# X's blocks turned by VectorE at two of the five levels of a recurrence's triangular inverse

**Profile.** The page is one execution under the profiler, slowest core; times in us unless marked ns, Lnnn a source line. Parts: engine busy times, 40 slices in busy tenths (PEclk is TensorE's granted clock), DMA queues, the critical chain, the costliest instruction groups (busy, mean ns, idle before and its releaser), DMA issues.

```text
span 3026.3 us, 57743 instructions
## 1 busy us (share of the span) xinstructions
PE 2764.5 (91%) x25062; PEld 1843.3 (61%) x25062; DVE 1139.1 (38%) x1685; ACT 941.4 (31%) x1575; POOL 177.7 (6%) x231
## 2 busy tenths in 40 slices
PE   8999999999998999999999989899999998766766
PEld 6877877878777878865333323345888874423322
DVE  4545655545455565442000001433555524000001
ACT  4435554434446545432110000203434321100000
POOL 0002000000002000000000000002323210000000
PEclk9999999999999999999999999899999998978777
DMA  7474235565663355534999999812000027999998
GB/s 260 172 285 158 98 142 185 188 272 191 235 230 112 126 184 203 188 120 171 401 422 421 421 421 420 340 63 75 10 16 10 10 76 307 398 421 421 418 421 333
DMA packets 101400, 707.11 MB, mean 234 GB/s; under 512 B 11780, under 2 KB 12548, under 8 KB 18224
## 3 DMA queue, kind: packets, MB, share of 16 engines
q1 hardware_dynamic: 90864, 657.17, 55.2%
q10 hardware_dynamic: 9648, 43.91, 3.8%
q0 software_dynamic: 656, 2.52, 0.2%
HBM read 702.47 MB, written 1.07 MB: 232 GB/s over the span
## 4 chain that ended last, share of the span: by engine, by line
PE 70%; DMA 19%; DVE 5%; ACT 4%; issue 1%; SPq 0%; POOL 0%; ACTq 0%; POOLq 0%; DVEq 0%
DMA weight_ring<-in_stream 19%; PE banks L2040 9%; PE banks L650 7%; PE banks L652 7%; PE banks L651 7%; PE banks L1870 3%; PE banks L2405 3%; PE banks L1017 3%; PE banks L1019 2%; PE banks L1018 2%; PE banks L2451 2%; PE banks L2826 2%; PE banks L2824 2%; PE banks L2836 2%; ACT front L1281 1%; PE banks L1177 1%
## 5 line engine op out<-in xcount | busy, mean ns | idle before, releaser
L2040 PE MATMUL banks<-weight_ring,scratch 128*32 128x256 f32 (+1 forms) x4304 | 564.8, 504 | 151.9 <-DMA weight_ring<-in_stream 150.1
L2040 PEld LDWEIGHTS banks<-weight_ring,scratch 128*32 128x32 f32 (+1 forms) x4304 | 184.8, 128 | 511.5 <-DMA weight_ring<-in_stream 262.0
L647 DVE TENSOR_TENSOR split_high<-weight_ring,split_high 128x1024 fp32r<-128x1024 f32 x198 | 242.2, 1229 | 256.1 <-ACT split_high L642 255.2
L642 ACT CAST split_high<-weight_ring 128x1024 fp32r<-128x1024 f32 x198 | 206.9, 1052 | 286.6 <-PE banks L652 224.0
L2191 DVE TENSOR_TENSOR scratch<-scratch,banks 128x512 f32<-128x512 f32 (+1 forms) x32 | 17.7, 555 | 575.1 <-PE banks L2040 575.1
L1369 DVE TENSOR_TENSOR split_high<-weight_ring,split_high 128x1024 fp32r<-128x1024 f32 x128 | 161.3, 1269 | 160.4 <-ACT split_high L1266 160.3
L650 PE MATMUL banks<-split_high,features_low 128*128 128x512 f32 x480 | 189.8, 395 | 0.0
L652 PE MATMUL banks<-split_high,features_high 128*128 128x512 f32 x480 | 187.1, 390 | 0.0
L651 PE MATMUL banks<-split_high,features_high 128*128 128x512 f32 x480 | 186.8, 389 | 0.0
L1266 ACT CAST split_high<-weight_ring 128x1024 fp32r<-128x1024 f32 x128 | 133.4, 1049 | 164.9 <-PE banks L1019 158.9
L3199 ACT COPY scratch<-banks 128x256 f32<-128x256 f32 (+1 forms) x192 | 95.4, 517 | 242.5 <-PE banks L2826 179.1
(11 more groups left out here) (423 smaller groups left out, 4682.0 us busy)
## 6 DMA issues: line engine op xcount, KB each, us to landing
weight_ring<-in_stream SPq DMA_DIRECT2D x624, 1024.0 KB, 10.7
scratch<-in_kept ACTq DMA_DIRECT2D x20, 1024.0 KB, 10.0
scratch<-in_pair_rows ACTq DMA_DIRECT2D x8, 448.0 KB, 3.8
scratch<-in_kept ACTq DMA_DIRECT2D x6, 512.0 KB, 6.1
scratch<-in_lora ACTq DMA_DIRECT2D x2, 1536.0 KB, 17.7
front<-in_gain_rows ACTq DMA_DIRECT2D x5, 512.0 KB, 3.9
bias<-bias_rows POOLq DMA_DIRECT2D x1, 2304.0 KB, 13.8
scratch<-in_routing ACTq DMA_DIRECT2D x1, 1040.5 KB, 5.1
```

The lines of the kernel that those rows point to most:

```text
L642: act.copy(split[i % 4][0], source(i)).then_inc(*self.rounded.up())
L647: dve.tensor_tensor(lo, source(i), hi.bitcast(F32), ALU.subtract).then_inc(*self.rest.up())
L2040: last = pe.matmul(self.psum[q * M:(q + 1) * M, (GATE, UP, DOWN)[part], 0:W], left, w[j][:, q * W:(q + 1) * W], start=(k == 0), stop=(k == ...
```

**Old kernel.**

| | before |
|---|---|
| median of 3 runs | 3024.91 us (3022.34 to 3027.74) |
| profiled execution | 3028.55 us, span 3026.3 us |
| recurrence's levels (L2824, first and last start) | 2092.9 to 2483.8 us |
| TensorE busy in six windows of 50 us from 2100 | 48.1, 47.5, 48.3, 50.0, 49.6, 47.7 us |
| VectorE busy in the same | 26.2, 26.4, 26.8, 28.8, 27.7, 25.2 us |
| ScalarE busy in the same | 21.9, 20.1, 20.0, 21.1, 21.6, 17.6 us |
| TensorE transposes of X (L2826), 2100 to 2560 | 312, busy 52.6 us |
| TensorE idle with nothing to wait for (issue), 2130 to 2480 | 4.6 us before L2824, 4.2 before L2880, 2.9 before L2836 |

**Computes.**

```python
def wkv_scan(r, decay, k, v, a_vec, b_vec, s0, reverse):
    def step(s, inp):
        r_t, w_t, k_t, v_t, a_t, b_t = inp
        sa = jnp.einsum('bhvk,bhk->bhv', s, a_t)
        s = s * w_t[:, :, None, :] + sa[..., None] * b_t[:, :, None, :] + v_t[..., None] * k_t[:, :, None, :]
        return s, jnp.einsum('bhvk,bhk->bhv', s, r_t)
    xs = tuple(jnp.swapaxes(t, 0, 1) for t in (r, decay, k, v, a_vec, b_vec))
    s_final, ys = lax.scan(step, s0, xs, reverse=reverse)
    return jnp.swapaxes(ys, 0, 1), s_final
```

**Patch.** At levels 1 and 5, TensorE no longer transposes X and ScalarE no longer saves its transpose. VectorE turns X's 32x32 blocks in place of them, with three transposes: one for the chunks that stay in their row half, two that take the others across the halves. At level 5 it takes only the 32 columns that dx uses. Z's matmuls write to the other halves and banks at these levels, and dx reads accordingly. The turn of level 5 follows place(l, 4) in VectorE's order, that of level 1 (of the unit whose levels begin in the next stage) follows place(l, 5). Levels 2, 3 and 4 stay as they are.

```diff
@@ -2668,6 +2668,8 @@
         Bt.append(A[:, self.MOD + U:self.MOD + 2 * U])
         ZX = take(2 * U)
         Z, XT = (ZX[:, o:o + n].rearrange("p (b c) -> p b c", b=2) for o, n in ((0, U // 2), (U // 2, U)))
+        XC = XT.rearrange("p g (t c) -> p g t c", t=4)
+        crossed, turned_by_pe = [n for n in range(1, 6) if n in (1, 5)], [n for n in range(1, 6) if n not in (1, 5)]
         GW = take(2 * U).rearrange("p (h t c) -> p h t c", h=2, t=4)
         MT = take(U).rearrange("p (c t k) -> p c t k", c=2, t=4)
         Sbd = tiles(take(4 * P), 4)
@@ -2692,9 +2694,9 @@
              "w_logits a_logits sums_incl sums_excl sums_all turned_a turned_b turned_k turned_r scored_ab scored_kr "
              "summed_lak z_ready dx_ready gw_ready mtkv_ready ht_begun ht_ready stepped y_ready").split())
         (w_added, a_added, kd_ready, b_ready, kt_ready, bt_ready, at_ready, rt_ready, x_begun, lak_masked, lr_masked,
-         x_placed, ht_saved, state_ready, y_saved, bon_summed, bonus_added) = map(sem, (
+         x_placed, x_turned, ht_saved, state_ready, y_saved, bon_summed, bonus_added) = map(sem, (
              "w_added a_added kd_ready b_ready kt_ready bt_ready at_ready rt_ready x_begun lak_masked lr_masked "
-             "x_placed ht_saved state_ready y_saved bon_summed bonus_added").split())
+             "x_placed x_turned ht_saved state_ready y_saved bon_summed bonus_added").split())
         (w_tanh, a_tanh, pinv_ready, pin_ready, pex_ready, pc_ready, a_saved, b_saved, k_saved, r_saved, lab_saved,
          lakv_saved, x_saved, z_saved, gw_saved, mt_saved) = map(sem, (
              "w_tanh a_tanh pinv_ready pin_ready pex_ready pc_ready a_saved b_saved k_saved r_saved lab_saved "
@@ -2820,21 +2822,29 @@
                     pe.wait_ge(x_placed.sem, 5 * u + n - 1)
                 for t in range(4):
                     for h, c in quads:
-                        out = self.psum[half(h ^ c), LB + c, 32 * t:32 * t + 32].rearrange("p (a j) -> p a j", j=2 ** n)
-                        pe.matmul(out, Lab[d][half(c), h ^ c, t, :], side(X[d][half(c), h ^ c, t, :], n, 1 - d), start=True, stop=True)
-                for t in range(4):
+                        g = h ^ c
+                        to, bank = (g ^ c, LB + g) if n in crossed else (g, LB + c)
+                        out = self.psum[half(to), bank, 32 * t:32 * t + 32].rearrange("p (a j) -> p a j", j=2 ** n)
+                        last = pe.matmul(out, Lab[d][half(c), g, t, :], side(X[d][half(c), g, t, :], n, 1 - d), start=True, stop=True)
+                for t in range(0 if n in crossed else 4):
                     last = pe.transpose(self.psum[:, LB + t // 2, 256 + t % 2 * P:256 + (t % 2 + 1) * P], X_rows[d][:, cols(t)], ident[:, :])
                 last.then_inc(*z_ready.up())
 
             def dx(u, n):
                 pe.wait_ge(z_saved.sem, 5 * u + n)
-                pe.wait_ge(x_saved.sem, 5 * u + n)
+                if n in crossed:
+                    pe.wait_ge(x_turned.sem, len(crossed) * u + crossed.index(n) + 1)
+                else:
+                    pe.wait_ge(x_saved.sem, len(turned_by_pe) * u + turned_by_pe.index(n) + 1)
                 for t in range(4):
                     for h, c in quads:
-                        q = h ^ c
+                        g = h ^ c
                         at_ = t % 2 * P + c * HD
-                        last = pe.matmul(self.psum[half(c), LB + q, P + 32 * t:P + 32 * t + 32], XT[half(q), t // 2, at_:at_ + HD],
-                                         Z[half(q), c, 32 * t:32 * t + 32], start=True, stop=True)
+                        if n in crossed:
+                            xt, zs = XC[half(g ^ c), g, t, :], Z[half(g ^ c), g, 32 * t:32 * t + 32]
+                        else:
+                            xt, zs = XT[half(g), t // 2, at_:at_ + HD], Z[half(g), c, 32 * t:32 * t + 32]
+                        last = pe.matmul(self.psum[half(c), LB + g, P + 32 * t:P + 32 * t + 32], xt, zs, start=True, stop=True)
                 last.then_inc(*dx_ready.up())
 
             def gw(u):
@@ -3062,6 +3072,17 @@
                                                self.psum[:, LB + g, P:2 * P].rearrange("p (t a j) -> p t a j", t=4, j=2 ** n))
                 last.then_inc(*x_placed.up())
 
+            def turn_x(u, n):
+                d = u % 2
+                if n == 1:
+                    dve.wait_ge(x_begun.sem, u + 1)
+                else:
+                    dve.wait_ge(x_placed.sem, 5 * u + n - 1)
+                at_ = slice(32 * d, 32 * d + 32) if n == 5 else slice(0, HD)
+                dve.transpose(XC[:, 0, :, at_], X[d][:, 0, :, at_])
+                dve.transpose(XC[half(1), 1, :, at_], X[d][half(0), 1, :, at_])
+                dve.transpose(XC[half(0), 1, :, at_], X[d][half(1), 1, :, at_]).then_inc(*x_turned.up())
+
             def keys(u):
                 dve.wait_ge(a_tanh.sem, u + 1)
                 dve.wait_ge(t1_ready.sem, u // 2 + 1)
@@ -3168,6 +3189,7 @@
                     state(b, 2)
                 if l is not None:
                     place(l, 4)
+                    turn_x(l, 5)
                 if g is not None:
                     decay_a(g)
                 if b is not None:
@@ -3177,6 +3199,8 @@
                     begin_x(f)
                 if l is not None:
                     place(l, 5)
+                if f is not None:
+                    turn_x(f, 1)
                 if b is not None:
                     state(b, 5)
                 if g is not None:
@@ -3223,7 +3247,8 @@
             def save_z(u, n):
                 d = u % 2
                 copy(Z, self.psum[:, LB:LB + 2, 0:P], z_ready, 5 * u + n, z_saved)
-                act.copy(side(XT, n, d), side(self.psum[:, LB:LB + 2, 256:512], n, d)).then_inc(*x_saved.up())
+                if n in turned_by_pe:
+                    act.copy(side(XT, n, d), side(self.psum[:, LB:LB + 2, 256:512], n, d)).then_inc(*x_saved.up())
 
             def save_r(u):
                 if u >= 2:

```

**After the run.** The kernel now needs 0.92% more time.

The changed kernel takes 3051.86 us (median of 5 runs, 3045.54 to 3058.93) against 3025.38 us before in the same comparison: ratio 1.0092, 95% interval 1.0071 to 1.0113, so 26.5 us slower. The profiled execution has a span of 3054.7 us.

What follows compares the result with a forecast made beforehand. TensorE sets the recurrence's pace; the 19 us of removed transposes is spent waiting for VectorE, and 12 to 14 us more is lost over 15 stages, less some pauses: +10 us, 3035 us, range 3013 to 3046 us.

Steps and rivals of the forecast that it cites:

- That TensorE's saving is not kept: Levels 1 and 5: each 0.59 us of removed transposes, 19 us in all, is spent waiting for VectorE's later states.
- The turns' price: VectorE's three transposes per level, ahead of a state: 0.24 us each for 128 columns, 0.7 us at level 5, 1.0 at level 1.
- The loss per stage: Beyond the spent saving, output matmuls come some 0.5 us later at level 5, 0.4 at level 1; 12 to 14 us over 15 stages.
- That pauses of TensorE's own take some back: In the recurrence, TensorE's issue pauses, about 12 us in all, may take back some of the 12 to 14 us lost.

**Why the prediction had the right direction and the wrong size.**

In what follows, place n is VectorE's writing of level n into X, and states 1 to 6 are VectorE's part of the chain of states: TensorE's step n needs state n - 1, GpSimd's spread follows the later states, and an output matmul (y_state) follows each spread. z and dx are a level's two groups of matmuls, z(5) and dx(5) those of level 5, and gw is the first use of the finished X.

**The main cause.** VectorE's turns stand in its in-order queue directly ahead of states that TensorE's steps need. TensorE's steps waited 0.7 us in all for states before and 23.3 us after (2100 to 2500 us). With the same turns moved behind those states the kernel took 3019.63 us instead of 3051.86, slightly faster than before (ratio 0.9984, 0.9971 to 0.9998).

**That TensorE's saving is not kept: right.** The prediction counted 19 us of transposes gone (0.59 us at two levels of 16 units) and said that TensorE would spend them waiting. With the transposes put back on TensorE, unused, beside the turns, the kernel took 3052.61 us: they are free there, in the time of the kernel. Even with the turns left out altogether it took 3011.95 us, 11.5 us below before, because state 3 then comes 1.00 us after place 4 in any case and had only 0.43 us of slack (from the state's start to step 4 it was 0.77 us before, 0.34 when TensorE waits).

**The turns' price: too low, the first step that failed.** It took 0.7 us for level 5 and 1.0 us for level 1 from the spacing of other VectorE work, 0.19 us for 64 columns and 0.33 for 256. Measured, the state comes 1.12 us later behind place at level 5 and 1.37 us at level 1. Three transposes of 128 columns stand 0.33, 0.32 and 0.33 us apart and three of 256 columns 0.44, 0.45 and 0.48: the second, the third and the operation behind them start only when the one before has ended. The operations that gave the prediction its spacings overlap by 0.08 to 0.09 us, and so does the first transpose behind place 5 or behind a state. The second and third transposes also cross the row halves, so whether it is the transposing or the change of halves that keeps them apart no run tells. The turn of level 5 also waits 0.13 us for the end of place 4, which a state behind place does not. The Trainium skill, "Vector Engine (DVE) Microarchitecture Reference", section 3.8, says of the transpose mode that it sustains one element per cycle per lane. This trace fits a steady rate of that kind: 128 columns more cost 134 ns (305 to 439 ns on 64 partitions), about 1 ns a column. Besides that each instruction costs some 0.17 us by these figures (an estimate), three times a level, and the halves on 64 partitions are as dear as the full one on 128: 0.30 and 0.31 us.

**The loss per stage: 0.8 to 0.9 us predicted, some 2.0 measured; in part the same step, in part a second one that failed.** At level 5 the sum had step 4 0.3 us later and the output matmul 0.5 us; they came 0.69 (1.12 less 0.43 of slack) and 0.91 us later, and the turn's true price, 0.4 us above the forecast one, makes up that miss. At level 1 the sum had the output matmul behind the spread of state 6 0.4 us later, with all of the slack between state 5 and step 6 taken off. Step 6 does come only 0.95 us later after dx(5) (1.37 less 0.42 of slack). But in every other stage state 6 does not hang on step 6: it comes 1.50 us after state 5 in both kernels, behind VectorE's own work, and there the output matmul comes the whole 1.37 us later (3.70 to 5.07 us after dx(5)); in the others it comes 0.87 us later (3.57 to 4.44). The prediction had read a stage of the second kind and took its path for all. gw, right behind, starts 1.14 us later (3.95 to 5.09 us after dx(5), by the intervals' medians). Together the three parts are 0.69 + 0.22 + 1.14 = 2.05 us a stage, 24.6 us over 12 stages, where the traces show 25.2 (302.3 to 327.5). That the two are so near is in part luck: in the changed kernel's trace the output matmul to dx(5) also takes 6.6 us more over the 12 stages, at the low clock, and in the trace of before two of the stages last 28.8 and 29.8 us (23.4 to 25.5 otherwise), behind pauses of TensorE's own and at the low clock, which about cancels it (gw to the next z(5) is 7.1 us shorter over the 12 stages in the changed kernel). The runs without that help say the same of the waits: level 5 alone with its transposes put back cost 13.1 us and level 1 alone 12.6, together 25.7 of the 26.5 us of both.

**That pauses of TensorE's own take some back: not so.** It had deducted 2 to 4 us for issue pauses. From 2100 to 2500 us the pauses before matmuls come to 12.1 us, against 12.9 in the kernel before, so they do not absorb the waits.

**What it left out: the granted clock.** Right behind 1.2 us waits before step 4, TensorE's granted clock falls to 0.5 (1.2 GHz) in seven stretches between 2120 and 2450 us of the changed kernel, against two such stretches in the kernel before, which stand behind pauses of TensorE's own of 1.81 and 1.72 us. The same 1.2 us wait stands in the other five of the 12 stages too, and the clock stays up there. With level 5 alone turned by VectorE the kernel took 3042.72 us, 19.3 us above before, with ten such stretches; with the transposes put back to shorten the wait it took 3034.99 us, 13.1 us above before, with two. In the changed kernel itself the share is open: with all transposes put back the trace has one such stretch up to 2450, and the time is the same (3052.61 us).

**Each level loses by itself.** Level 5 alone costs 19.3 us, level 1 alone 12.6 us; there is no good half of the change in this order.

**What to carry to other kernels.**

Work taken from the busiest engine is worth only what the wait behind it lets through: compare the removed time (here 0.59 us) with the slack of the chain that ends at the next instruction (here 0.43 us), not with the engine's busy share. An instruction given to a half-idle in-order engine belongs behind whatever the busy engine needs next, as far as its own reader allows; here that order alone was worth some 33 us. Price small instructions by their own kind: three short ones cost 1.0 us where the elements suggested 0.7. And read a chain in more than one stage: here the slack that one stage showed was missing in every other one.

**What the runs showed of the hardware.**

- VectorE's 32x32-block transposes take 0.31 us for 128 fp32 columns and 0.44 us for 256, on 64 partitions as on 128, across the row halves as within them. Three in a row, the second and third across the row halves, do not overlap; behind a state (0.28 us long) the first starts 0.20 us after the state's start. The Trainium skill, "VectorE: DVE Perf Modes", section "The three transpose paths", gives 311 ns for a 128x128 bf16 tile turned block by block. The fp32 one of the same shape took 0.31 us here.
- TensorE's crossed matmuls (other halves and banks) run at the same pace: with the turns left out, the 32 matmuls of z and of dx at level 5 take 0.45 us from the first start to the last, as before; at level 1 z takes 0.51 us (0.49 before) and dx 0.60 (0.59).
- With waits of 1.20 us ahead of step 4 (level 5 alone) the mean granted clock was 0.86 from 2300 to 2350 us, though TensorE was busy for 47.2 of the 50 us; with waits of 0.61 us it was 1.00. Idle times of 1.2 us and more did not always bring the low clock (in the changed kernel behind seven of the 12 before step 4), and with level 1 alone turned by VectorE it fell twice behind idle times of about 0.8 us. In a stretch at 0.57 (2238 to 2246 us of the changed kernel) 64 score matmuls took 1.58 us from first start to the next group's, against 1.09 us.
